# A hybrid decoder layer on eight cores: weight loads spaced out, loads wait for stores of their kind, norms moved ahead, last tile in two pieces

### What is the reference?

```python
x = x + 0.5 * _swiglu(_rms(x, g_ffn1), w_ffn1_in, w_ffn1_out)
mix, new_state = _mixer(_rms(x, g_mix), ...)
x = x + mix
x = x + 0.5 * _swiglu(_rms(x, g_ffn2), w_ffn2_in, w_ffn2_out)
y = _rms(x, g_final)

# _mixer
z, xbc, dt, q, k, v, g, gk_lr = _split(h @ w_in, SSD_SPLITS + GLA_SPLITS)
conv = conv_b + sum(xpad[:, i:i + l] * conv_w[i] for i in range(CONV_W))
xs, bm, cm = _split(silu(conv), ...)
y, ssd_new = _ssd_chunked(xh, softplus(dt + dt_bias), -exp(a_log), bh, ch, ssd0)
y = _rms((y + d_skip * xh) * silu(z), g_ssd)
log_a = log_sigmoid(gk_lr @ w_gk2 + b_gk) / 16
o, gla_new = _gla_chunked(q * GLA_DK ** -0.5, k, v, log_a, gla0)
o = _rms(o, g_gla) * silu(g)
return concatenate([y, o]) @ w_out, ...
```

### Which lines change?

Six things change in the planner and in the waits of loads.

- A weight load is no longer placed right behind the last use of its slot. `spread` places it when 9000 columns of matmul have passed since the load before it, or when its first user is less than 16 units away.
- A load of projections waits for the stores of its own kind (q, k and gates; the convolution; v; z; g) and no longer for all stores of the half. The first loads of half 0 and the loads of sample states stand inside the projection, ahead of most late z and g tiles; the first loads of half 1 stand ahead of WO.
- The norm of the last tile before the projection of half 0 and before the second FFN of half 0 is made one tile earlier. Squares and sums of tile 1 of half 1 move out of the FFN into the projection of half 0; both tiles of that norm now square into the shared room.
- The last down projection of the last FFN has its last tile of 512 in two pieces of 256, and the final norm follows piece by piece.
- The recurrence steps of half 0 are merged also into the first part of the projection of half 1 (v, q and the gates, up to the convolution), whose units now have a cost.
- In the FFNs of half 1 four blocks, not three, run tile by tile at the head.

```diff
@@ -164,7 +164,9 @@
 NOB = 8
 OB_GATES, OB_XBC, OB_END = (0, 1, 2, 3, 6, 7), (0, 1, 2, 3, 4, 5), (0, 1, 2, 3)
 TH, SC, PA = (4, 5), (6, 7), (6, 7, 8, 9)
-TILES = [[(0, 384), (384, 384), (768, 384)], [(1152, 512), (1664, 512)]]
+
+TILES = [[(0, 384), (384, 384), (768, 384)], [(1152, 512), (1664, 512), (1664, 256), (1920, 256)]]
+NTILE = [3, 2]
 BASE = [0, 1152]
 CHUNKS = [list(range(0, 9)), list(range(9, 17))]
 
@@ -199,46 +201,50 @@
     return nrm[:1] + units[:gap - 1] + weave(units[gap - 1:], nrm[1:])
 
 
-def tile_by_tile(h, of_tile, last):
-
-    nt = len(TILES[h])
-    out = of_tile(0)
-    for ti in range(1, nt):
-        out += ahead(of_tile(ti), last(ti - 1), 4)
+def tile_by_tile(of_tile, last, tiles):
+
+    out = of_tile(tiles[0])
+    for before, ti in zip(tiles, tiles[1:]):
+        out += ahead(of_tile(ti), last(before), 4)
     return out
 
 
-HEAD = 3
-
-
-def ffn_units(f, h, norms, last):
-
-
-    nt = len(TILES[h])
+HEAD = [3, 4]
+
+
+def ffn_units(f, h, norms, last, end=None):
+
+
+    nt = NTILE[h]
     out, m0 = [], 0
     for g, G in enumerate(GROUPS):
         ms = list(range(m0, m0 + G))
         if g == 0:
             for ti in range(nt):
-                fa = [("FA", f, h, g, m, ti) for m in ms[:HEAD]]
-                out += ahead(fa, norms(ti + 1), 2) if ti + 1 < nt else fa
-            ms = ms[HEAD:]
+                fa = [("FA", f, h, g, m, ti) for m in ms[:HEAD[h]]]
+                n = norms(ti)
+                out += ahead(fa, n, 2) if n and n[0][0] == "NS" else weave(fa, n)
+            ms = ms[HEAD[h]:]
         for m in ms:
             for ti in range(nt):
                 out.append(("FA", f, h, g, m, ti))
         m0 += G
         fb = lambda ti: [("FB", f, h, g, dc, ti) for dc in range(8)]
-        out += tile_by_tile(h, fb, last if g == len(GROUPS) - 1 else lambda ti: [])
+        if g == len(GROUPS) - 1:
+            out += tile_by_tile(fb, last, end or range(nt))
+        else:
+            out += tile_by_tile(fb, lambda ti: [], range(nt))
     return out
 
 
 def wo_units(h, last):
-    return tile_by_tile(h, lambda ti: [("WO", h, dc, ti) for dc in range(8)], last)
+    return tile_by_tile(lambda ti: [("WO", h, dc, ti) for dc in range(8)], last, range(NTILE[h]))
 
 
 def proj_units(h, norms, nxt):
 
-    nt = len(TILES[h])
+
+    nt = NTILE[h]
     out = []
 
     for ti in range(nt):
@@ -251,7 +257,7 @@
             part += [("DT", h), q[0], ("GA", h, ti), ("DU", h)] + nxt[:1] + [q[1]] + nxt[1:2]
         else:
             part += q
-        out += ahead(part, norms(ti + 1), 3) if ti + 1 < nt else part
+        out += ahead(part, norms(ti), 3)
 
     xb = [(cc, ti) for cc in range(8) for ti in range(nt)]
     zg = [("TM", h, w, c) for w in "zg" for c in CHUNKS[h]]
@@ -272,13 +278,19 @@
             out.append(("XH", h) + xb[k + 1])
         if k >= 3:
             out.append(("XF", h) + xb[k - 3])
+        if k == n // 2:
+            out += nxt[10:11]
+        if k == n and nxt:
+            out += [("LDqkb", 0), ("LDv", 0)]
         upto = len(other) * min(k + 1, n) // n
         out += other[done:upto]
         done = upto
         if k >= n:
             out += late[:1]
             late = late[1:]
-    return out + nxt[2:] + late
+    if not nxt:
+        return out
+    return out + [("LDxc", 0)] + nxt[2:10] + late[:2] + nxt[11:] + [("LS", q) for q in range(3)] + late[2:] + [("LDz", 0), ("LDg", 0)]
 
 
 def sample_slots():
@@ -306,11 +318,7 @@
 
 def rec_slots(h, offset):
 
-    loads = [("LD" + w, CHUNKS[h][0]) for w in ("qkb", "xc", "z", "v", "g")]
-    if h == 0:
-        slots = [loads + [("LS", q) for q in range(3)]] + sample_slots()
-    else:
-        slots = [loads]
+    slots = [[]] + (sample_slots() if h == 0 else [])
     ps = [p for p in CHUNKS[h] if p > 0]
     start = len(slots)
     for i, p in enumerate(ps):
@@ -332,7 +340,10 @@
         return GROUPS[u[3]] * TILES[u[2]][u[5]][1]
     if k == "WO":
         return 8 * TILES[u[1]][u[3]][1]
-
+    if k == "QK":
+        return 8 * TILES[u[1]][u[3]][1]
+    if k in ("TM", "XB"):
+        return 8 * 512
     return 0
 
 
@@ -351,31 +362,54 @@
     return out
 
 
+SPACING, SOON = 9000, 16
+
+
 def make_order():
-    nA, nB = len(TILES[0]), len(TILES[1])
+    nA, nB = NTILE
     none = lambda ti: []
     o = norm(0, 0, 0)
-    o += ffn_units(0, 0, lambda ti: norm(0, 0, ti), lambda ti: norm(1, 0, ti))
+    o += ffn_units(0, 0, lambda ti: norm(0, 0, ti + 1) if ti + 1 < nA else [], lambda ti: norm(1, 0, ti))
     o.insert(o.index(("N1", 0, 0, nA - 1)) + 1, ("AX",))
-    o += proj_units(0, lambda ti: norm(1, 0, ti) if ti == nA - 1 else [], norm(0, 1, 0))
-    u = ffn_units(0, 1, lambda ti: norm(0, 1, ti), lambda ti: norm(1, 1, ti))
-    u += proj_units(1, lambda ti: norm(1, 1, ti), [])
-    o += merge(u, rec_slots(0, 8))
+    o += proj_units(0, lambda ti: norm(1, 0, nA - 1) if ti == 0 else [], norm(0, 1, 0) + norm(0, 1, 1)[:2])
+    u = ffn_units(0, 1, lambda ti: norm(0, 1, 1)[2:] if ti == 0 else [], lambda ti: norm(1, 1, ti))
+    pu = proj_units(1, lambda ti: norm(1, 1, 1) if ti == 0 else [], [])
+    k = pu.index(("XH", 1, 0, 0))
+    o += merge(u + pu[:k], rec_slots(0, 8)) + pu[k:]
+    o += [("LD" + w, CHUNKS[1][0]) for w in ("qkb", "xc", "z", "v", "g")]
     o += wo_units(0, lambda ti: norm(2, 0, ti))
-    u = ffn_units(1, 0, lambda ti: norm(2, 0, ti) if ti == nA - 1 else [], none)
-    i = u.index(("FA", 1, 0, 0, 0, 1))
+    u = ffn_units(1, 0, lambda ti: norm(2, 0, nA - 1) if ti == 0 else [], none)
     o += merge(u, rec_slots(1, 9))
     o += wo_units(1, lambda ti: norm(2, 1, ti))
     fin = lambda h, ti: [("YS", h, ti), ("Y1", h, ti)] + [("Y2", h, ti, kc) for kc in range(8)]
-    u = ffn_units(1, 1, lambda ti: norm(2, 1, ti), lambda ti: fin(1, ti))
+    u = ffn_units(1, 1, lambda ti: norm(2, 1, 1) if ti == 0 else [], lambda ti: fin(1, ti), (0, 2, 3))
     fins = []
     for ti in range(nA):
         fins += fin(0, ti)
     k = len(u) // 8
     n = len(u) - 60
     o += u[:k] + weave(u[k:n], fins) + u[n:]
-    o += fin(1, nB - 1)
+    o += fin(1, 3)
     return o
+
+
+def spread(order, slots, first_use, last_use):
+
+
+    freed = {}
+    for s in range(len(slots) - NR):
+        freed.setdefault(last_use[s], []).append(s + NR)
+    out = [("WL", s) for s in range(NR)]
+    pending, since = [], 0
+    where = {u: k for k, u in enumerate(order)}
+    for k, u in enumerate(order):
+        out.append(u)
+        since += cost(u)
+        pending += freed.get(u, [])
+        while pending and (since >= SPACING or where[first_use[pending[0]]] - k < SOON):
+            out.append(("WL", pending.pop(0)))
+            since = 0
+    return out
 
 
 class Plan:
@@ -407,6 +442,8 @@
             i.setdefault(kind, []).append((b, last.get(b)))
             if kind == "ob":
                 self.stores[b] += 1
+                if u[0] in ("QK", "GA", "XF", "TM"):
+                    self.kinds[(u[1], "qkb" if u[0] in ("QK", "GA") else "xc" if u[0] == "XF" else u[2])] = list(self.stores)
                 until = ("ob%s" % b, 16 * self.stores[b])
             last[b] = until
 
@@ -423,8 +460,6 @@
         for u in order:
             k = u[0]
             i = dict(c)
-            if u == ("FA", 0, 1, 0, 0, 0) or u == ("WO", 0, 0, 0):
-                self.half_stores.append(list(self.stores))
             self.at[u] = i
             self.order.append(u)
             use = []
@@ -432,6 +467,7 @@
                 h, ti = u[-2:]
                 i["xr"] = [self.xready.get((h, ti, d), 0) for d in range(8)]
                 i["y1"] = y1pe
+                i["sqm"] = self.at[("N1", 0, 1, 0)]["pe"] + 1 if u == ("NS", 0, 1, 1) else 0
                 i["xfree"] = max(xread[b] for b in cols_of(h, ti))
                 c["ac"] += 8
             elif k in ("N1", "Y1"):
@@ -475,11 +511,11 @@
                 self.gready[(f, h, g, ti)] = c["dv"]
             elif k == "FB":
                 f, h, g, dc, ti = u[1:]
-                i["g"] = self.gready[(f, h, g, ti)]
+                i["g"] = self.gready[(f, h, g, min(ti, NTILE[h] - 1))]
                 mend = sum(GROUPS[:g + 1])
                 i["slot"] = slot((f, h, "B", g, dc // 2), f * FSLOTS + mend + 4 * g + dc // 2, 2 * GROUPS[g] * 128)
                 use = [i["slot"]]
-                i["x"] = self.xready.get((h, ti, dc), 0)
+                i["x"] = self.xready.get((h, min(ti, NTILE[h] - 1), dc), 0)
                 self.bank_rel.append(("dv", c["dv"] + 1))
                 c["pe"] += 1
                 c["dv"] += 1
@@ -577,15 +613,8 @@
                     self.slot_rel.append(0)
                 self.slot_rel[s] = c["pe"]
                 last_use[s] = u
-
-        nxt = {}
-        for s in range(len(self.slots) - NR):
-            nxt.setdefault(last_use[s], []).append(("WL", s + NR))
-        out = [("WL", s) for s in range(NR)]
-        for u in self.order:
-            out.append(u)
-            out += nxt.get(u, [])
-        self.order = out
```

(48 more changed lines are left out.)

### What did one profiled run look like?

The page is one execution under the profiler, slowest core; times in us unless marked ns, Lnnn a source line. Parts: engine busy times, 40 slices in busy tenths (PEclk is TensorE's granted clock), DMA queues, the critical chain, the costliest instruction groups (busy, mean ns, idle before and its releaser), DMA issues.

```text
span 1521.1 us, 25271 instructions; the slowest of 8 cores (1505.2 to 1521.1 us)
## 1 busy us (share of the span) xinstructions
PE 1399.8 (92%) x7785; PEld 739.8 (49%) x7859; DVE 880.2 (58%) x1651; ACT 502.5 (33%) x1119; POOL 339.4 (22%) x475
## 2 busy tenths in 40 slices
PE   4899999999978989898887988999999998999995
PEld 2466666545434444444433445666666653444442
DVE  3454545647747756575754656676667655546446
ACT  4301011358633232233354644323232323322113
POOL 1000000000224444443410211443333410000000
PEclk9999999999989999999999999999999999999998
DMA  9734434257768853546256853454536343466342
GB/s 206 183 56 72 77 55 74 47 118 155 178 173 199 200 108 82 101 89 112 50 91 140 193 124 67 93 111 82 100 75 115 70 86 52 91 122 130 59 77 111
DMA packets 104162, 164.50 MB, mean 108 GB/s; under 512 B 25936, under 2 KB 61664, under 8 KB 104032
## 3 DMA queue, kind: packets, MB, share of 16 engines
q0 software_dynamic: 26784, 86.16, 35.4%
q1 hardware_dynamic: 77248, 76.72, 16.3%
HBM read 210.91 MB, written 38.09 MB: 164 GB/s over the span
## 4 chain that ended last, share of the span: by engine, by line
PE 78%; DVE 6%; DMA 6%; issue 4%; ACT 3%; POOL 1%; SPq 0%; DVEq 0%; ACTq 0%; POOLq 0%
PE pd L765 72%; PE pr L765 5%; DMA b_x<-xT 2%; DVE b_xn L1246 2%; DMA b_ring<-wst 1%; ACT b_buf L1011 1%; DVE b_buf L1246 1%; POOL b_t L1496 1%; ACT L1011 1%; DMA b_mixed<-st_ssd 1%; ACT b_rstd L1011 1%; DMA qkb_t<-b_buf 1%; DMA b_qkb<-qkb_t 0%; DMA zg_t<-b_buf 0%; DVE b_mtok L1246 0%
## 5 line engine op out<-in xcount | busy, mean ns | idle before, releaser
L765 PE MATMUL pd<-b_xn,b_ring 128*128 128x384 bf16 (+2 forms) x4003 | 785.7, 353 | 45.6 <-DVE b_xn L1246 25.1
L765 PEld LDWEIGHTS pd<-b_xn,b_ring 128*128 128x128 bf16 x4040 | 397.1, 99 | 408.5 <-issue 85.4
L765 PE MATMUL pd<-b_gT,b_ring 128*128 128x384 bf16 (+1 forms) x1738 | 331.5, 347 | 2.8 <-DVE b_x L1246 1.5
L1506 POOL DMA_DIRECT2D b_ring<-wst x186 | 103.7, 558 | 943.4 <-PE pd L765 907.4
L1011 ACT ACTIVATE b_buf<-pd 128x384 f32<-128x384 f32 (+1 forms) x274 | 147.2, 540 | 503.0 <-PE pd L765 497.4
L1246 DVE SCALAR_TENSOR_TENSOR b_buf<-b_buf,pd 128x384 f32<-128x384 f32 (+1 forms) x220 | 133.4, 607 | 283.4 <-ACT b_buf L1011 282.9
L765 PEld LDWEIGHTS pd<-b_gT,b_ring 128*128 128x128 bf16 x1760 | 169.7, 98 | 147.2 <-issue 2.6
L1246 DVE SCALAR_TENSOR_TENSOR b_x<-pd,b_x 128x384 f32<-128x384 f32 (+1 forms) x320 | 190.9, 608 | 77.2 <-PE pd L765 75.1
L1243 DVE TENSOR_TENSOR b_gT<-b_buf,pd 128x384 bf16<-128x384 f32 (+1 forms) x220 | 133.7, 608 | 52.3 <-PE pd L765 39.0
L1246 DVE SCALAR_TENSOR_TENSOR b_xn<-b_x,b_pv,b_rstd 128x384 bf16<-128x384 f32 (+1 forms) x120 | 75.5, 684 | 36.4 <-ACT b_rstd L1011 34.2
L765 PE MATMUL pd<-b_ring,b_xn 128*128 128x512 bf16 x395 | 91.7, 379 | 1.1 <-issue 0.2
(11 more groups left out here) (143 smaller groups left out, 1068.4 us busy)
## 6 DMA issues: line engine op xcount, KB each, us to landing
b_ring<-wst POOLq DMA_DIRECT2D x120, 512.0 KB, 7.3
b_ring<-wst POOLq DMA_DIRECT2D x32, 384.0 KB, 4.8
b_ring<-wst POOLq DMA_DIRECT2D x32, 320.0 KB, 4.6
zg_t<-b_buf SPq DMA_DIRECT2D x34, 256.0 KB, 6.0
b_qkb<-qkb_t SPq DMA_DIRECT2D x17, 384.0 KB, 3.8
yT<-b_buf SPq DMA_DIRECT2D x24, 192.0 KB, 4.4
b_xc<-xc_t SPq DMA_DIRECT2D x17, 256.0 KB, 5.4
b_zs<-zg_t SPq DMA_DIRECT2D x17, 256.0 KB, 3.0
```

What stands on the lines that cost most here:

```text
L765: return e.matmul(out, lhsT=lhsT, rhs=rhs, start=start, stop=stop)
L1506: e.dma_start(out=slotv(s)[:, 0:cols], in_=wst_d[src, :, 0:cols]).then_inc(sem["w%d" % (s % NR)], 16)
```

### How fast was the old version?

| | |
|---|---|
| time, median of 3 runs | 1520.48 us (1520.13 to 1739.9) |
| profiled execution, its own time | 1522.64 us |
| its span | 1521.1 us |
| spans of the 8 cores | 1505.2 to 1521.1 us |
| TensorE matmul busy | 1399.8 us, 92% |
| VectorE busy | 880.2 us, 58% |
| ScalarE busy | 502.5 us, 33% |
| GpSimd busy | 339.4 us, 22% |
| DMA | 164.50 MB, 108 GB/s in the mean |

### What was predicted before the run?

TensorE was taken as the bound, busy for 1399.8 of 1521.1 us. Savings of 11, 7, 3, 6 and 2 us sum to 29; 27 were taken off for collisions on ScalarE and VectorE, giving 1493 us, range 1476 to 1512.

### Did it help?

The kernel now needs 0.74% less time.

The changed kernel takes 1509.79 us in the median of 4 runs (1507.03 to 1729.39), the kernel before 1520.31 us beside it. The ratio is 0.9926, with a 95% interval of 0.9903 to 0.9948: 11 us faster, and not the 27 us forecast. The highest time of either kernel is from a disturbed run, in which the cores of one die had a lower clock, and is left out of the ratio; without it the medians are 1508.40 and 1520.13 us.

A forecast was written before the change was run, and what follows sets the result against it.

The forecast's parts named there:

- The hole at the start of the first recurrence: Start of the first recurrence: loads waiting only for their own kind's stores, issued earlier, and an earlier norm give back 11 us.
- The last tile in two pieces: Last 20 us: a last piece of 256 halves the final norm, less some 1 us for extra weight loads: 6 us.
- The middle of the second projection and the waits for weights: Second projection's middle (5.5 us lost) and weight waits (13.5 us): spaced loads and steps taken into the gates return 7 us.
- Spreading the recurrence steps: First recurrence: the same steps spread over some 9% more matmul columns, worth perhaps 3 us.
- The fourth head block: Last FFN: a fourth head unit gives 2 us.
- The rival that the prediction named: Held-back weights arrive late, recurrence steps hold up ScalarE between gates, holes of 5 to 9 us recur: 1530 us.

### Why was the prediction wrong?

The forecast was 1493 us, from 29 us in savings; measured were 1509.79 us, 11 us faster than before. The direction was right. The main cause of the gain is one that the forecast had as its small term: recurrence steps of half 0 taken on into the projection of half 1 give 10 us. Point by point:

**The hole at the start of the first recurrence (11 us forecast) gave nothing.** This is the largest step that failed. It read the chain of store and load, 7.06 and 7.29 us, as latency that an earlier issue would hide. TensorE is busy for 48.3 us of the 60 from 400 to 460 us before and for 48.5 after, and two things keep the hole open. One is the transfers. The loads now wait for stores of their own kind, but the load of the convolution tiles stands in SyncE's queue from 413.8 to 423.2 us, with nothing issued behind it; buffers stay full and TensorE waits 3.4 and 4.4 us. With the loads moved behind the stores these two waits vanish, and 3.3 us for the same load and 3.2 us for a weight load come in their place, with the DMA engines at a share of 1.00; that kernel took 1507.94 us. That the DMA engines are the limit is read from their share, and not shown by a run with less to move. The other is VectorE: the norm's scaling stands there behind steps of the recurrence. TensorE waits for it for 3.8 to 4.1 us over the cores, 5.5 to 6.6 before, since only the squares and sums of that norm were moved ahead.

**The last tile in two pieces (6 us forecast) had the wrong sign.** What stands behind the last down projection fell from 17.7 us to 11.9, 4.7 us of it by the pieces (16.6 with a whole last tile). The forecast priced the pieces at 1 us of weight loads ahead of it. The weight loads cost nothing that shows: what the pieces cost is VectorE. Eight output scalings of the tile before, 0.75 us each and 512 wide, stand among tiles of 256 for which TensorE needs 0.7 us, so VectorE becomes the limit, TensorE gets holes of about 1 us, and its clock falls. The stretch ahead grew by 8.7 us against the same kernel with a whole last tile, which took 1502.94 us and not 1509.79. With those scalings moved behind everything the stretch was back at 242.1 us, as with the whole tile (242.2).

**The middle of the second projection and the waits for weights (7 us forecast, from spaced weight loads and steps taken over into the gates) gave a loss.** The hole in the middle is as it was: TensorE waited 6.9 us there and now waits 6.6, because ScalarE waits for a store to land before it can evict the next tile (9.0 us before, 8.2 now), and the change left that as it was. Of the 13.5 us of waits for weights, 8.8 stand at the start of the kernel, and are 8.8 still. The spacing saves 2.4 us in the output projection of half 0, and yet the kernel without it took 1501.69 us, ratio 0.9869 against 0.9926: it costs 6 to 9 us. Some of that is found where sample states are loaded: the loads of those states land later with the spacing (5.7 us in the mean, 5.1 without), and TensorE waits for converted states for 8.4 us on the slowest core and 2.5 without. The rest is open.

**Spreading the recurrence steps (3 us forecast) was mis-sized: it gives 10 us.** This is the main cause of the gain that was measured. With the steps back in the FFN alone, the kernel took 1519.48 us, ratio 0.9990, nearly the time before. Over 9% more columns TensorE's waits for VectorE's steps halve, from 25.6 to 12.5 us. The forecast took the gain as in proportion to the columns. Whether the greater distance between steps does it, or that fewer of them follow one another directly (13, not 18), was not tried.

**The norm of the last tile before the second FFN of half 0 was left out of the sum, and gives 8 us alone** (1512.68 us, ratio 0.9943). The forecast had nothing for it. The wait it takes away is only 3.7 us, in a stretch of 307.6 us that looked full. In the 20 us around that wait TensorE was busy for 15.98 us at a clock of 0.83; with the wait gone it was busy for 19.93 us at 1.00. The Trainium skill, page "TensorE: Matmul & The Clock Gate", section "What's actually happening", says that the array's clock is let through at half rate, 1.2 of 2.4 GHz, when the engine hasn't been busy. The trace agrees: the clock was under full speed where the wait stood, and at full speed without it.

**The fourth head block (2 us)** fits: the last FFN with a whole last tile took 242.2 us, 244.4 before. It was not run by itself, so that is argued and not shown.

So the sum is: 10 us from the steps, 8 from the norm, 2 from the head block, less 6 to 9 for the pieces and 6 to 9 for the spacing, which leaves 2 to 8 of the 11 measured; the rest of 3 us or more isn't assigned. The rival that the prediction named, late weights and steps that collide between the gates, at 1530 us, was right in that the spaced loads cost time, and wrong in the steps, which gave most of the gain.

### What carries over to other kernels?

Before a load is issued earlier to hide its latency, look at the DMA share of that window, and at what else the first work waits for: at 0.94 here an earlier issue gained nothing, the load that waited at the head of its queue kept the stores behind it from going out, and a third of TensorE's wait was for VectorE. A sum of waits must be split by place before it is priced: 8.8 us of the 13.5 for weights stood at the start, out of the change's reach. A tile cut in two to shorten the end must be looked at together with what shares VectorE with it: the per-tile work left over from the wider tile decides. In a stretch that looks full, a single short wait ahead of a dense run of matmuls is worth a look: here it cost about twice its length.

### What did the runs show of the hardware?

- A wait of 3.7 us on TensorE cost 7.3 to 7.6 us. With the wait gone TensorE was busy for 4.0 us more in those 20 us, and the granted clock was 1.00 and not 0.83, which is another 3.4 us.
- In the 20 us from 420 us, with its DMA engines at a share of 0.94 to 1.00, a core moved 204 to 237 GB/s, and a load of 384 KB took 7.3 to 13.9 us to land, where 3.8 us is its median over the kernel before.
- Weight loads issued sooner or later change the time of the slowest core by 6.5 us (1507.3 and 1500.8 us in the mean of the runs) and that of the median core by 3.3 us. With them spaced, a load of an SSD state took 5.7 us to land in the mean, and 5.1 us without.
- Matmuls of 256 columns ran at 120 ns each in a full stretch. A group of down projections with its last tile in such pieces, which loads each weight of that tile twice, took 18.8 us, and 19.0 with the tile whole.
